# Attention scores from 32 partitions, two maps in two row tiles, in place of masked query copies over 128 partitions

### What is the reference?

```python
def block(q_blk):
    s = jnp.einsum('bhcqd,bhckd->bhcqk', q_blk, k).astype(jnp.float32) * scale   # c: two maps, d = 32
    p = jax.nn.softmax(s, axis=-1)
    a = p[:, :, 0] - lam * p[:, :, 1]
    return jnp.einsum('bhqk,bhkv->bhqv', a.astype(v.dtype), v)
```

### What does the change do?

The masked copies and the mask are removed, with the semaphore that announced them. A score product now takes the 32 partitions of one map from `qkT` for both operands. The two maps of a step lie in neighbouring groups of 32 partitions (rows 0 to 31 and 32 to 63, or 64 to 95 and 96 to 127) and go, as before, into two banks.

```diff
-        strip = at("strip_mask", K0 + 1.78125, [P, 4])
-        qm = at("q_masked", 80, [P, 2, 4, 4, P])
...
-            ch(pool.memset(strip[:], 0.0))
-            for m in range(4):
-                ch(pool.memset(strip[32 * m:32 * m + 32, m:m + 1], 1.0))
-            pool.nop().then_inc(s["ident_ready"], 1)
...
-            def q_masked(t, m):
-
-                act.activation(qm[:, t % 2, m], qkT[:, 0, :, t * P:(t + 1) * P], ACT.Identity,
-                               scale=strip[:, m:m + 1]).then_inc(s["qm_ready"], 1)
-            act.wait_ge(s["ident_ready"], 3)
-            act.wait_ge(s["q_ev"], 8)
-            for m in range(4):
-                q_masked(0, m)
...
-                if 1 <= h <= 4 and t + 1 < NT:
-                    q_masked(t + 1, h - 1)
...
                     g = 2 * h + c
-                    pe.wait_ge(s["qm_ready"], 4 * t + g % 4 + 1)
-                    mm(score_bank(n, c)[:], qm[:, t % 2, g % 4, g // 4, :], qkT[:, 1, g // 4, :],
+                    r = slice(QK * (g % 4), QK * (g % 4) + QK)
+                    mm(score_bank(n, c)[:], qkT[r, 0, g // 4, t * P:(t + 1) * P], qkT[r, 1, g // 4, :],
                        start=True, stop=True).then_inc(s["sc_mm"], 1)
```

More of the change, by code:

```diff
@@ L359, in program @@
           pe_prep cq_ready bx_ready nat_dup af_ready inraw_ready in_tr in_done outm_ready k_mm k_ev kd_ready kp_half
-           qm_ready dve_prep ada_mm ada_row ada_tr ada_col m_rt mod_stored mod_loaded dve act pool   lam_e act_trig
+           dve_prep ada_mm ada_row ada_tr ada_col m_rt mod_stored mod_loaded dve act pool   lam_e act_trig
           row_rt x_ready x_tr h_ev u_mm xp_read xp_ready u_ev slab_loaded u_loaded q_mm q_sq q_ss head_rt q_n q_tr q_ev v_ev s_zero s_mm s_ev s_swapped scan_done
```

### Where does the old version spend its time?

The page is one execution under the profiler, slowest core; times in us unless marked ns, Lnnn a source line. Parts: engine busy times, 40 slices in busy tenths (PEclk is TensorE's granted clock), DMA queues, the critical chain, the costliest instruction groups (busy, mean ns, idle before and its releaser), DMA issues.

```text
span 1512.5 us, 45587 instructions
## 1 busy us (share of the span) xinstructions
PE 1372.8 (91%) x18649; PEld 773.2 (51%) x18649; DVE 523.9 (35%) x1333; ACT 302.1 (20%) x840; POOL 447.0 (30%) x653
## 2 busy tenths in 40 slices
PE   2899999989969999999999889698999999899990
PEld 2347555565445555555555445254555555455550
DVE  3897647773373222222222112021212222121226
ACT  4223266652221111111111011011111111110110
POOL 4054998927401221222212111011111111121220
PEclk8899999999969999999999999799999999999995
DMA  9641246765559989999999999999999999999967
GB/s 243 245 56 29 84 98 187 246 182 164 225 224 373 414 345 374 377 414 413 412 415 412 415 414 394 417 404 417 380 415 413 416 416 416 414 415 416 415 265 279
DMA packets 108755, 493.49 MB, mean 326 GB/s; under 512 B 18032, under 2 KB 22432, under 8 KB 72064
## 3 DMA queue, kind: packets, MB, share of 16 engines
q1 hardware_dynamic: 98336, 468.55, 80.0%
q0 software_dynamic: 8416, 16.98, 3.1%
q10 hardware_dynamic: 1888, 6.30, 1.2%
HBM read 474.18 MB, written 17.84 MB: 325 GB/s over the span
## 4 chain that ended last, share of the span: by engine, by line
PE 65%; DMA 16%; SPq 9%; DVE 5%; ACT 2%; issue 2%; ACTq 0%; DVEq 0%; POOLq 0%
PE bank L2023 25%; PE bank L2005 14%; DMA w_ring<-mlp_w 11%; SPq L521 8%; PE bank L1678 5%; PE bank L1850 4%; DMA w_split<-mlp_w 2%; PE bank L1776 2%; PE bank L1670 2%; PE bank L2041 2%; PE bank L1998 2%; DMA x_all<-x 1%; PE bank L1785 1%; SPq L524 1%; PE bank L1695 1%
## 5 line engine op out<-in xcount | busy, mean ns | idle before, releaser
L2023 PE MATMUL bank<-w_ring,xs_T 128*32 128x256 f32 x10240 | 590.5, 384 | 10.9 <-DMA w_ring<-mlp_w 10.9
L2023 PEld LDWEIGHTS bank<-w_ring,xs_T 128*32 128x32 f32 x10240 | 330.1, 112 | 234.0 <-DMA w_ring<-mlp_w 16.7
L2005 PE MATMUL bank<-w_ring,act_T 128*32 128x256 f32 x4592 | 292.4, 390 | 32.1 <-DMA w_ring<-mlp_w 32.0
L1551 DVE TENSOR_SCALAR glu<-bank 128x128 f32<-128x128 f32 x160 | 46.7, 292 | 456.7 <-PE bank L2023 456.7
L2005 PEld LDWEIGHTS bank<-w_ring,act_T 128*32 128x32 f32 x4592 | 133.3, 111 | 131.5 <-issue 24.2
L1060 ACT ACTIVATE bank<-glu 128x128 f32<-128x128 f32 x160 | 44.5, 278 | 711.1 <-DVE glu L1551 711.1
L803 POOL DMA_INDIRECT ys_rows<-y_rows_sb,row_idx x80 | 82.5, 1031 | 302.3 <-DVE y_rows_sb L1085 297.6
L795 POOL COPY row_idx<-row_table 128x1 int32 x80 | 16.4, 206 | 456.9 <-PE bank L1992 444.1
L1085 DVE TENSOR_TENSOR y_rows_sb<-bank,gate_quarters 128x256 f32<-128x256 f32 x80 | 34.0, 425 | 338.9 <-PE bank L2005 338.9
L781 POOL DMA_INDIRECT xs<-h_rows,row_idx x82 | 85.7, 1045 | 85.8 <-POOL row_idx L795 56.1
L1678 PE MATMUL bank<-dense_ring,h_T 128*128 128x512 f32 x192 | 83.7, 593 | 0.6 <-ACT kpad L900 0.6
(11 more groups left out here) (389 smaller groups left out, 1386.6 us busy)
## 6 DMA issues: line engine op xcount, KB each, us to landing
w_ring<-mlp_w SPq DMA_DIRECT2D x368, 1024.0 KB, 21.6
ada_half<-ada_w SPq DMA_DIRECT2D x16, 1024.0 KB, 5.0
w_split<-mlp_w SPq DMA_DIRECT2D x32, 512.0 KB
dense_ring<-w_in SPq DMA_DIRECT2D x4, 2048.0 KB, 12.1
dense_ring<-ada_w SPq DMA_DIRECT2D x3, 2048.0 KB, 31.5
final_rows<-ys_rows SPq DMA_DIRECT2D x4, 1024.0 KB, 13.0
final_rows<-ys_rows SPq DMA_DIRECT2D x2, 2048.0 KB, 14.3
ada_slab<-ada_w SPq DMA_DIRECT2D x1, 2048.0 KB, 42.2
```

The source lines that it names most:

```text
L2005: last = mm(bk[BLK * j:BLK * j + BLK, 0:ZW], x(h0 + i), w_half(SLOT[n], i)[:, ZW * j:ZW * j + ZW], start=False, stop=(stop and i == 1))
L2023: last = mm(bank[q][BLK * j:BLK * j + BLK, 0:ZW], x_part(k), w_half(SLOT[n], q)[:, ZW * j:ZW * j + ZW], start=False, stop=(k == KT - 1))
```

### How fast was the old version?

| what | before |
|---|---|
| median time, us | 1515.98 |
| profiled execution, time / span, us | 1514.2 / 1512.5 |
| granted TensorE clock, mean of the span (share of full speed) | 0.954 |
| attention stage, from its first to its last score product, us from the start | 202.8 to 328.9 |
| 204 to 235 us: busy us of TensorE / VectorE / ScalarE, granted clock | 30.77 / 17.98 / 23.65 of 31.00, 1.00 |
| 235 to 268 us: the same | 31.86 / 24.43 / 20.15 of 33.00, 1.00 |
| 268 to 297 us: the same | 28.79 / 21.77 / 18.05 of 29.00, 1.00 |
| 297 to 334 us: the same | 33.76 / 28.05 / 23.50 of 37.00, 1.00 |
| 470 to 1450 us (experts): share in which the DMA engines were busy, GB/s | 1.00, 406 |
| masked query copies on ScalarE | 16, median 722 ns each, first at 201.9 us |

### Did it help?

The edit cost 2.0% of the run time.

The changed kernel takes 1549.49 us (median of three runs, 1547.91 to 1551.64) against 1515.98 us: a ratio of 1.0203, 95% interval 1.0176 to 1.0231. It is slower by 33.5 us, where 19 us less was forecast. The profiled execution took 1551.64 us, with a span of 1549.9 us; its mean granted clock is 0.914, against 0.954 before.

The account below looks back on a forecast made before the run. TensorE was taken to bound the kernel where the change acts. Gains of 19 us (filled steps), 1 (DMA), 2 (steps without filler) and 1.5 (masks), less 4 (detours), gave about 19 us: 1516 to 1497 us, range 1488 to 1509.

Parts of the forecast that it names:

- Two row tiles with a bank each do the same: Score products in attention: two row tiles run side by side, a pair falls from about 1.9 us to about 1.0.
- 0.9 us off TensorE in each of 32 steps: Attention steps: the shorter score pair saves 0.9 us of TensorE each; 21 filled steps give 19 us.
- The clock taken as given: Whole attention stage: durations counted at full clock, with no term for what the changed products do to it.
- rivals: Score products: row tiles don't overlap, 1523 us with drains (slower, chance 0.03) or about 1514 us without (within 0.5%, 0.12).
- The rival named: Score products: no overlap, each entry and exit drains the array, 0.14 us twice a step; 1523 us; chance of slower 0.03.
- Detours of the attention output: On VectorE and ScalarE in attention: hidden so far, they take back some 4 us of the gain.
- The DMA around steps 12 to 15: 7.55 us of DMA for the modulation's weights in the chain, not hastened by shorter steps; about 1 us gained there.
- The small terms: First masks gone from the front, about 1.5 us, and seven steps without filler at 0.25 us, 2 us.
- The first masks: At the front of attention: their removal gives about 1.5 us.
- Steps without filler: Attention steps 3.05 us apart, near what VectorE and ScalarE need: seven at 0.25 us, 2 us gained.
- Step 16: Attention: counted in steps 0 to 11 and 16 to 24, filled and bound by TensorE, at 0.9 us each.
- The gain should pass through whole: After attention: what follows starts from its end, expert weights' transfers too, so all of about 19 us reaches the end.

### Why was the prediction wrong?

**The main cause.** TensorE's clock fell from 2.4 to 1.2 GHz in step 11 of the 32 attention steps and stayed there: it was granted 0.50 from 248 to 370 us, and the stage took 165.5 us instead of 132.7. These 32.8 us are nearly the whole loss (the medians differ by 33.5 us, the two profiled executions by 37.4). Two things are behind it, and both were shown. A wait of 2.04 us for VectorE set it off, and the score products from row tiles, which use 32 of the array's 128 rows each, kept it down. With a wait of 2.12 us put into the kernel before, the clock fell as well but was back some 3 us later (1522.99 us). With the two long waits taken out of the changed kernel, it took 1503.87 us, 14.4 us less than the kernel before. With row tiles shorter waits were enough, too: the clock fell after 1.46 and 1.61 us, each in one trace, while the kernel before held 1.00 through waits of 1.62 and 1.70 us.

**"Two row tiles with a bank each do the same" as four column tiles: right.** They ran side by side; the pair and the step shrank as long as the clock held. The Trainium skill says the same in "TensorE: Matmul & The Clock Gate", section "Why this matters for your kernels": products of a small depth in distinct row groups run concurrently. The trace agrees, with 1.06 us from the start of a pair to the next product, against 1.82 us before (301.50 us to the line below, from the kernel before).

```profile
303.32 0.60 PE L1806 MATMUL bank<-ident,probs 128*128 128x128 f32 x4
```

**"0.9 us off TensorE in each of 32 steps": mis-sized, then reversed.** At full clock a step with filler (other work of TensorE between the attention products) went from 4.18 to 3.48 us, 0.70 us less: the pair had held TensorE for 1.82 us from its start to the next product's, not the 1.9 us over which its records stretch, and came down to 1.06. After step 11 the clock undid it: 6.52 us, 2.34 us more than before.

**The clock taken as given: the step that failed.** Prediction and rivals alike counted durations at full clock; the table of the kernel before shows 1.00 in all of attention. The sum has no term for what the changed products do to the clock, and gives no reason for leaving it out. With the pair's two products one after the other, 32 rows each, the clock fell in the first pair without a wait over 0.8 us and the kernel took 1646.95 us; the masked copies with the same added waits kept it at 1.00 and took 1525.74 us. The rival named, no overlap and a drain at each change of tiles (1523 us), was not what happened: the kernel came out slower, as that rival has it, but for another reason.

**Detours of the attention output, to "take back some 4 us": the right place, priced by length.** The wait that set off the fall is one of them. TensorE stood 2.04 us for VectorE's copy of the attention output, which came behind two S5 operations. It cost not its own 2 us but the clock, and the stage came out 32.8 us longer.

**The DMA around steps 12 to 15, "about 1 us" of gain there: wrong kind of cost.** That shorter steps run into the loads of the modulation's weights was right. With the wait for VectorE in step 11 taken away, TensorE waited 2.17 us for one of them; what that cost was not 2 us but the clock, and the kernel stayed at 1543.5 us.

**The small terms: roughly right.** The first masks were to give 1.5 us at the front; the wait ahead of the first score product went from 1.70 to 0.79 us, 0.9 us less. Steps without filler were to give 0.25 us each; with both long waits taken out, the three of them that ran at full clock took 8.42 us against 9.14 before, 0.24 us less each. Step 16, counted among the filled ones, has no filler.

**"The gain should pass through whole": right in kind.** From the first Toeplitz product to the end of the span the kernels before and after both take 1177 us, so the stage's length decides. With both long waits taken out and the clock held for most of the stage, it was 12.1 us shorter and the kernel 14.4 us faster; 19 us had been forecast.

**What stays open.** Whether it is the number of rows at work or the tiling as such that lets the clock fall wasn't tried (no run had pairs of 64 rows). Nor was the kernel before run with both long waits taken out, so the share of the row tiles in the 14.4 us isn't known.

### What carries over to other kernels?

A product that uses less of the array can cost more than it saves: after such a change, look at the granted clock of the stage first, and then at whether products that weren't touched have become longer. A wait that was harmless before (here 1.06 us, which became 2.04) can set off a fall from which row-tiled work doesn't bring the clock back, so when you pack small products into row tiles, take the stage's long waits out with the same change, and price the waits by the clock and not by their length. An engine that the profile calls busy throughout is no sign of a full clock.

### What the hardware did that had not been expected

- TensorE was busy in 116.00 of 116.00 us and its granted clock was 0.50 all the same. The Trainium skill, "TensorE: Matmul & The Clock Gate", Part 1, says that the gate goes by how busy TensorE has been; busy as the profile counts it was not enough here.
- Row tiles one at a time brought the clock down within 2 us of the first product, out of a stretch at 1.00; the same schedule on the whole array held 1.00 for 136 us.
- After a fall, the clock was back in 3 to 4 us over products that use all 128 rows: modulation products and a masked score pair in one run, tripled transposes and value products in another. In the changed kernel it came back only behind the last row-tiled pair, at about 371 us, and so it did in the other runs with row-tiled pairs where it stayed down: 3.6 to 6.0 us after the end of the last pair.
- Tripling the transposes, which adds TensorE work that nobody needs, made the changed kernel 24 us faster; the wait in step 11 was gone with it.
